# One decoder layer: the input norm applied after the input projection, and another order of products in the delta-rule answer

**Trace summary.** The page is one execution under the profiler, slowest core; times in us unless marked ns, Lnnn a source line. Parts: engine busy times, 40 slices in busy tenths (PEclk is TensorE's granted clock), DMA queues, the critical chain, the costliest instruction groups (busy, mean ns, idle before and its releaser), DMA issues.

```text
span 1335.5 us, 28468 instructions
## 1 busy us (share of the span) xinstructions
PE 1320.1 (99%) x11525; PEld 1290.6 (97%) x11525; DVE 830.4 (62%) x1184; ACT 681.6 (51%) x974; POOL 116.5 (9%) x227
## 2 busy tenths in 40 slices
PE   8999999999999999999999999999999999999998
PEld 7998999898999999899999999999999999999997
DVE  7888787876969665676555555555555554544443
ACT  6666666664857754664444344444343444344342
POOL 3111101010310000200000000000000024310000
PEclk9999999999999999999999999999999999999999
DMA  8563636364756465456655555555555566675552
GB/s 247 159 190 112 202 114 201 114 206 127 227 174 201 147 194 185 134 173 206 183 178 179 182 181 181 179 182 178 184 178 183 179 195 199 206 246 185 180 180 91
DMA packets 227976, 238.31 MB, mean 178 GB/s; under 512 B 11507, under 2 KB 221718, under 8 KB 227628
## 3 DMA queue, kind: packets, MB, share of 16 engines
q1 hardware_dynamic: 220628, 218.86, 53.3%
q0 software_dynamic: 7264, 18.24, 4.9%
HBM read 225.55 MB, written 11.74 MB: 178 GB/s over the span
## 4 chain that ended last, share of the span: by engine, by line
PE 91%; DVE 6%; ACT 2%; issue 1%; POOL 0%; DVEq 0%; ACTq 0%; POOLq 0%
PE ps L692 27%; PE ps L693 27%; PE ps L694 27%; PE ps L762 2%; DVE w_lo L1800 1%; DVE conv L1980 1%; ACT w_hi L1284 1%; PE ps L837 1%; PE ps L720 0%; PE ps L985 0%; PE ps L922 0%; PE ps L904 0%; PE ps L872 0%; DVE Ss L2154 0%; PE ps L847 0%
## 5 line engine op out<-in xcount | busy, mean ns | idle before, releaser
L1800 DVE TENSOR_TENSOR w_lo<-raw,w_hi 128x1024 fp32r<-128x1024 f32 x408 | 500.0, 1227 | 418.0 <-ACT w_hi L1284 417.4
L1284 ACT ACTIVATE w_hi<-raw 128x1024 fp32r<-128x1024 f32 x408 | 431.1, 1060 | 526.6 <-PE ps L694 515.0
L692 PE MATMUL ps<-act_hi,w_hi 128*128 128x264 f32 x2232 | 644.1, 289 | 0.1
L693 PE MATMUL ps<-act_lo,w_hi 128*128 128x264 f32 x2232 | 633.3, 284 | 0.0
L694 PE MATMUL ps<-act_hi,w_lo 128*128 128x264 f32 x2232 | 632.5, 283 | 0.0
L692 PEld LDWEIGHTS ps<-act_hi,w_hi 128*128 128x128 f32 x2232 | 420.1, 188 | 6.5 <-issue 3.6
L693 PEld LDWEIGHTS ps<-act_lo,w_hi 128*128 128x128 f32 x2232 | 420.5, 188 | 1.4
L694 PEld LDWEIGHTS ps<-act_hi,w_lo 128*128 128x128 f32 x2232 | 419.2, 188 | 0.0
L693 PE MATMUL ps<-hid_lo,w_hi 128*128 128x264 f32 x696 | 197.8, 284 | 0.0
L692 PE MATMUL ps<-hid_hi,w_hi 128*128 128x264 f32 x696 | 197.7, 284 | 0.0
L694 PE MATMUL ps<-hid_hi,w_lo 128*128 128x264 f32 x696 | 197.6, 284 | 0.0
(11 more groups left out here) (428 smaller groups left out, 1055.7 us busy)
## 6 DMA issues: line engine op xcount, KB each, us to landing
raw<-in_w_in_dram SPq DMA_DIRECT2D x112, 512.0 KB, 3.7
raw<-in_w_gate_dram SPq DMA_DIRECT2D x88, 512.0 KB, 3.6
raw<-in_w_up_dram SPq DMA_DIRECT2D x88, 512.0 KB, 3.6
raw<-in_w_down_dram SPq DMA_DIRECT2D x88, 512.0 KB, 3.5
raw<-in_w_out_dram SPq DMA_DIRECT2D x32, 512.0 KB, 3.5
out_dram<-Ss POOLq DMA_DIRECT2D x12, 512.0 KB, 5.4
Ss<-in_state_gdn_dram POOLq DMA_DIRECT2D x8, 512.0 KB, 6.1
xtok<-in_x_prompt_dram SPq DMA_DIRECT2D x2, 1024.0 KB, 6.0
```

The costliest lines, as they stand in the source:

```text
L692: pe.matmul(out, wh, x_hi[:, kk], start=(kk == begin), stop=False)
L693: pe.matmul(out, wh, x_lo[:, kk], start=False, stop=False)
L1284: return act.activation(out, in_, f, **kw)
L1800: tt(w_lo[:, slot], raw[:, slot], w_hi[:, slot].bitcast(F32), sub).then_inc(lo_done, 1)
```

**Starting point.**

| | before |
|---|---|
| time, median of 3 | 1336.69 us |
| profiled execution's own time / span | 1337.02 / 1335.5 us |
| TensorE matmul busy | 1320.1 us (99%) |
| VectorE busy | 830.4 us (62%) |
| ScalarE busy | 681.6 us (51%) |
| chain that ended last | TensorE 91%, VectorE 6%, ScalarE 2%, issue 1% |
| granted TensorE clock | 0.999 |

**Computes.**

```python
h = rmsnorm(x, g_mix_pre)                     # per token: x * rsqrt(mean(x*x) + eps) * gain
proj = einsum('bld,de->ble', h, w_in)         # one input projection for all head groups
...
# gated delta rule, per head and chunk of 128 tokens; two chunks in the prompt
A = where(strict, bi * einsum('bhtd,bhsd->bhts', ki, ki) * gam, 0.0)
rhs = concatenate([bi * vi, bi * ki * exp(b)[..., None]], axis=-1)
sol = triangular_solve(eye + A, rhs, lower=True, unit_diagonal=True)
u = sol[..., :DV] - einsum('bhtd,bhde->bhte', sol[..., DV:], S)
o = einsum('bhtd,bhde->bhte', qi * exp(b)[..., None], S) + einsum('bhts,bhse->bhte', qk, u)
S_new = exp(b[..., -1])[..., None, None] * S + einsum('bhsd,bhse->bhde', ki * exp(b[..., -1:] - b)[..., None], u)
...
x = x + rmsnorm(mix, g_mix_post)              # then the gated feed-forward part and its residual
```

**Modification.** The row norm is no longer multiplied into the input. The turned input goes straight, times the gain, into `act_hi` and `act_lo`; the norm is spread by one matmul ahead of chunk 5 of the opening and kept in `rbc`, and VectorE multiplies each finished accumulator pair of the input projection by it, in place, before ScalarE empties the pair (28 pairs). The turning order mixes the two halves of the prompt, the row squares move behind the first splits on ScalarE, and the first `w_hi` split comes behind the first four `act_hi` tiles.

In the delta rule the odd chunk's answer was inverse times values, plus (minus inverse times keys) times state. It is now inverse times (values less keys times state): `kbe` times state at `hp` 26, a VectorE subtraction, the inverse at 27, the outputs and the state at 28 in place of 27.

```diff
+TURNS = [(0, 0), (0, 1), (0, 2), (1, 0), (0, 3), (1, 1), (1, 2), (1, 3)]
...
+            def spread_norm():
+
+                pe.wait_ge(n_dve, 4)
+                pe.wait_ge(x_ss, 2)
+                pe.wait_ge(raw_cp, 5)
+                pe.matmul(ps[:, RBC_BANK, RBC0:RBC0 + T], ones[:, :], norm_mv[:, :], start=True, stop=True).then_inc(n_pe, 1)
...
             def gate_columns():
...
-                        last = pe.matmul(ps[32 * j:32 * j + 32, GATE_BANK, 0:T], gw[:, 4 * i + j], hF[:, 4 * i + j],
+                        last = pe.matmul(ps[32 * j:32 * j + 32, GATE_BANK, 0:T], gw[:, 4 * i + j], xT[:, 4 * i + j],
                                          start=(i == 0), stop=(i == 3))
                 last.then_inc(st_pe, 1)
...
                 if hp == 24:
                     pe.wait_ge(mx["t"], 12 * n + 12)
                     for j in range(2):
-                        pe.matmul(ps[:, 4, j * P:j * P + P], TT[:, 2 * j, :], vb[:, 2 * j, :], start=True, stop=True)
-                    for j in range(2):
-                        last = pe.matmul(ps[:, 5, j * P:j * P + P], kbe[:, 2 * j + 1, :], TT[:, 2 * j + 1, :],
+                        last = pe.matmul(ps[:, 4, j * P:j * P + P], TT[:, 2 * j, :], vb[:, 2 * j, :],
                                          start=True, stop=True)
                     last.then_inc(mx["u0"], 1)
...
@@ -955,12 +952,17 @@
                 if hp == 26:
                     pe.wait_ge(mx["s1c"], n + 1)
                     for j in range(2):
-                        o = ps[:, 4, 256 + j * P:256 + j * P + P]
-                        pe.matmul(o, TT[:, 2 * j + 1, :], vb[:, 2 * j + 1, :], start=True, stop=False)
-                        last = pe.matmul(o, nwT[:, j, :], S[:, j, 0, :], start=False, stop=True)
+                        last = pe.matmul(ps[:, 4, 256 + j * P:256 + j * P + P], kbe[:, j, :], S[:, j, 0, :],
+                                         start=True, stop=True)
                     last.then_inc(mx["u1"], 1)
                 if hp == 27:
-                    pe.wait_ge(mx["u1c"], n + 1)
+                    pe.wait_ge(mx["u1c"], 2 * n + 1)
+                    for j in range(2):
+                        last = pe.matmul(ps[:, 5, j * P:j * P + P], TT[:, 2 * j + 1, :], vb[:, 2 * j + 1, :],
+                                         start=True, stop=True)
+                    last.then_inc(mx["u1"], 1)
+                if hp == 28:
+                    pe.wait_ge(mx["u1c"], 2 * n + 2)
                     for j in range(2):
                         pe.matmul(ps[:, 5, 256 + j * P:256 + j * P + P], k_end[:, 2 * j + 1, :], u[:, 2 * j + 1, :],
                                   start=True, stop=True)
...
+            for i, (t, q) in enumerate(TURNS):
+                if (t, q) == (1, 2):
+                    pe.wait_ge(raw_cp, 1)
+                if (t, q) == (1, 3):
+                    pe.wait_ge(x_ss, 1)
+                turn_raw(t, q)
+                if i == 3:
+                    turn_gains()
+            pe.wait_ge(raw_cp, 3)
             for c in range(OPEN_C):
+                if c == 0:
+                    pe.wait_ge(gain_in, 1)
                 if c == 1:
-                    pe.wait_ge(x_ss, COPIED)
+                    pe.wait_ge(raw_cp, 6)
+                if c == 5:
+                    spread_norm()
                 open_chunk(c)
...
             for q in range(4):
-                split(q // 2, 2 * q % RING, first=q < 2)
+                if q:
...
+                act.wait_ge(gain_in, 1)
...
+                for k in range(4 * q, 4 * q + 4):
+                    A(act_hi[:, k], xT[:, k], scale=params[:, G_MIX_PRE + k:G_MIX_PRE + k + 1]).then_inc(xn_hi, 1)
...
-                for k in range(4 * q, 4 * q + 4):
-                    act.wait_ge(n_dve, 5 if k == 0 else q + 6)
-                    A(act_hi[:, k], hF[:, k], scale=params[:, G_MIX_PRE + k:G_MIX_PRE + k + 1]).then_inc(xn_hi, 1)
+                    split(0, 0, first=True)
                 split(q // 2, 2 * q % RING + 1, first=q < 2)
...
+                if q in (1, 2):
+                    row_squares(q - 1)
+                if q == 2:
+                    act.wait_ge(x_ss, 6)
+                    A(xss[:, 1, 0:2], xss[:, 0, 0:2], ACT.Ln, scale=1.0 / D, bias=eps).then_inc(x_ss, 1)
+                    act.wait_ge(x_ss, 7)
+                    A(xss[:, 3, 0:2], xss[:, 1, 0:2], ACT.Exp, scale=-0.5).then_inc(x_ss, 1)
...
             def acc_ready(g):
-                act.wait_ge(pe_used, 7 if isinstance(g, int) and g == 0 else 4 * g + 4)
+                act.wait_ge(scaled, g + 1)
...
                 if pos == 12:
                     act.wait_ge(mx["u0"], n + 1)
                     A(u[:, 0:4:2, :], quad(4)[:, 0:2]).then_inc(mx["u0c"], 1)
-                    A(nwT[:, :, :], quad(5)[:, 0:2], scale=-1.0).then_inc(mx["u0c"], 1)
                     act.wait_ge(mx["s1"], n + 1)
                     A(S[:, :, 0, :], quad(6)[:, 0:2]).then_inc(mx["s1c"], 1)
                 if pos == 13:
-                    act.wait_ge(mx["u1"], n + 1)
-                    A(u[:, 1:4:2, :], quad(4)[:, 2:4]).then_inc(mx["u1c"], 1)
-                finish(pos, n)
-
-            def finish(pos, n):
-
-                if pos == 13:
+                    act.wait_ge(mx["u1"], 2 * n + 2)
+                    A(u[:, 1:4:2, :], quad(5)[:, 0:2]).then_inc(mx["u1c"], 1)
...
+                if pos == out_pos:
                     act.wait_ge(mx["so"], n + 1)
                     A(oT[:, :, 0:L], ps[:, 6, :].rearrange("p (j t) -> p j t", j=2)).then_inc(mx["oc"], 1)
...
+            def scale_group(g, par):
+
+                dve.wait_ge(pe_used, 7 if isinstance(g, int) and g == 0 else 4 * g + 4)
+                tt(acc(par), acc(par), rbc[:, :].unsqueeze(1).broadcast_to([P, 2, T]), mul).then_inc(scaled, 1)
...
-            raw_copy(1, 1)
-            norm_diagonal(1)
-            dve.wait_ge(n_pe, 4)
-            dve.tensor_copy(params[:, 0:112], ps[:, PAR_BANK, 0:112]).then_inc(gain_in, 1)
-            dve.wait_ge(n_pe, 5)
-            dve.wait_ge(raw_cp, 7)
-            scale_columns(slice(0, 1), 1)
-            scale_columns(slice(1, 4), 3)
+            for t, q in TURNS[0:4]:
+                raw_copy(t, q)
+            dve.wait_ge(n_pe, 7)
...
+            for t, q in TURNS[4:6]:
+                raw_copy(t, q)
...
             for q in range(4):
-                if q > 1:
-                    dve.wait_ge(x_ss, COPIED - 3 + q)
-                if q:
-                    scale_columns(slice(4 * q, 4 * q + 4), 4)
+                if q == 3:
+                    dve.wait_ge(x_ss, 8)
+                    for t in range(2):
+                        tsc(norm_mv[:, t * P:t * P + P], ident, xss[:, 3, t:t + 1], None, mul).then_inc(n_dve, 1)
...
                 lo(2 * q + 1, 2 * q % RING + 1)
...
+            dve.wait_ge(n_pe, 12)
+            dve.tensor_copy(rbc[:, :], ps[:, RBC_BANK, RBC0:RBC0 + T]).then_inc(n_dve, 1)
...
-                    tt(kbe[:, :, :], quad(6), up4(F_BETAEXP), mul).then_inc(mx["tm"], 1)
                 if pos == 3:
+                    dve.wait_ge(mx["eb"], n + 1)
+                    dve.wait_ge(mx["kb"], n + 1)
+                    tt(kbe[:, 0:2, :], kb[:, 1:4:2, :], eb[:, 1:4:2, :], mul).then_inc(mx["tm"], 1)
...
+                if pos == 12:
+                    dve.wait_ge(mx["u1"], 2 * n + 1)
+                    tt(vb[:, 1:4:2, :], vb[:, 1:4:2, :], quad(4)[:, 2:4], sub).then_inc(mx["u1c"], 1)
...
-                if pos == 13:
+                if pos == 14:
                     dve.wait_ge(mx["so"], n + 1)
...
                     for j in range(2):
                         stt(S[:, j, 1, :], S[:, j, 0, :], pair[:, F_EEND, 2 * j + 1:2 * j + 2],
                             quad(5)[:, 2 + j], mul, add).then_inc(mx["s2"], 1)
-                if pos == 14:
...
             def round_(r, kind, mixer, fin, ahead=lambda pos: None):
                 for pos in range(SLOTS):
+                    if pos == 0:
+                        scale_group(4 * r - 1, 1)
+                    elif pos % 4 == 0:
+                        scale_group(4 * r + pos // 4 - 1, (pos // 4 - 1) % 2)
                     ahead(pos)
                     lo(SLOTS * r + pos + AHEAD, (pos + AHEAD) % RING)
                     mixer(pos)
...
                 if pos == 6:
                     dve.wait_ge(st_pe, 2)
-                    dve.tensor_copy(bab[:, :], ps[:, GATE_BANK, 0:T]).then_inc(st_dve, 1)
+                    dve.wait_ge(n_dve, 5)
+                    tt(bab[:, :], ps[:, GATE_BANK, 0:T], rbc[:, :], mul).then_inc(st_dve, 1)
...
+                if pos in (7, 8, 12):
+                    g = (7, 8, 12).index(pos)
+                    scale_group(g, g % 2)
                 lo_at(pos)
```

More of the change, by code:

```diff
@@ L77 @@
 OPEN_C = 8
-SS_BANK, SUM_BANK, PAR_BANK, RBC_BANK, GATE_BANK = 3, 1, 6, 5, 5
-S_DONE, R_DONE, COPIED = 4, (5, 8), 10
+SS_BANK, SUM_BANK, PAR_BANK, RBC_BANK, GATE_BANK = 6, 7, 0, 4, 5
```

(90 more changed lines are left out.)

**After the run.** New time over old: 1.0188, so slower.

The changed kernel takes 1361.80 us (median of four runs, 1361.47 to 1363.03) against 1336.82 us (the kernel before with a fourth run; 1336.69 with three): the ratio is 1.0188, with a 95% interval of 1.0176 to 1.0201. It is 25 us slower.

What follows compares the result with a forecast made beforehand. TensorE was taken to bound the kernel, busy 1320.1 of 1335.5 us. Terms: 1336.7 - 1.8 (opening) + 0.5 (spread matmul) - 2.4 (inverse times keys) + 1.4 (new waits) = 1334.4; predicted 1334.2 us, range 1331.2 to 1338.0.

Steps and rivals of the forecast that it cites:

- The multiplications ahead of the evacuations: Input projection: 28 in-place scalings, some 0.65 us each, on VectorE, which has slack in most stretches; no term of their own.
- new waits: TensorE, over four delta rounds: about 1.4 us allowed, for later outputs shifting ScalarE's output square and the next pair's squares.
- the outputs, one half position later: Delta rule: with the sum at `hp` 30 staying, ScalarE's output square and next pair's squares shift by over 1 us.
- The opening: Start of kernel: first product near 14.1 us instead of 15.32, second set about 15.4 instead of 17.22; 1.8 us off.
- the spread matmul: Opening: the matmul spreading the norm now stands in TensorE's busy stream and costs 0.5 us.
- Inverse times keys: Delta rule, L946: this product disappears from TensorE, saving 2.4 us over four rounds.
- late evacuations: Slower case: they eat the opening's gain, outputs shift 1.5 us per round, waits over 6 us; about 1339 us; slower 0.08.

**Why the prediction was wrong.**

The main cause of the 25 us: 28 evacuations on ScalarE now wait for a multiplication that VectorE does late, and the work behind them in ScalarE's program order reaches TensorE late. With the multiplications left out the kernel took 1335.4 us; with the same work on VectorE but no wait for it, 1337.5; with them in place, 1361.8. With three of the multiplications put earlier in VectorE's order, in the delta rounds, it took 1350.4, and with three more of them earlier, in the HGRN2 rounds and at the end of the last one, 1341.1 against 1336.5.

- **The multiplications ahead of the evacuations were put at nothing, because VectorE has slack in most stretches: this is the step that failed.** The prediction named the order, but gave it no term of its own; its 1.4 us of new waits were for later outputs. The load is indeed cheap: 28 multiplications without the wait cost 2 us. What counts is when VectorE gets to one. The accumulators were finished, and VectorE was in 2.9 us of convolution taps; ScalarE sat idle for 2.66 us, and the copy that TensorE needed next stood behind the evacuation. That made three waits of 2.8 to 2.9 us in TensorE (8.5 us). The same pattern made most of 4.5 us at the HGRN2 outer products, 2.7 more at the gate products and most of 1.4 more ahead of the first delta round. The new waits were allowed 1.4 us in all; these four are 17.1, of which 1.7 stayed with the same work on VectorE and no wait for it (1.1 at the outer products, 0.6 ahead of the first delta round).
- **What a wait costs beyond its length was left out.** At five of the waits the granted clock stood near 0.50 for a while, up to 1.7 us lost each time, at most 8.6 us in all. The Trainium skill, page "TensorE: Matmul & The Clock Gate", section "What's actually happening", says that the clock has two levels, and that how busy the engine has been of late decides which is passed; the trace agrees, with 0.50 (1.2 GHz) and 1.00 (2.4 GHz) in stretches of two microseconds, and TensorE without work from 124.50 to 127.28, the clock still at 1.00 from 124 to 126 and at a mean of 0.78 from 126 to 128, where it first fell.
- **The wrong place was watched.** The forecast expected the outputs, one half position later, to push ScalarE's squares behind them by over 1 us, and with them TensorE's sum over the squares. With the new order of the answer alone the two squares came 0.7 and 0.2 us later, the kernel took 1336.3 us against 1336.5, and the wait for the squares stayed at 0.5. That wait had been misread: it stands ahead of the first delta round, where no output comes before it.
- **The opening, 1.8 us sooner, less 0.5 for the spread matmul: right in direction, a little too large.** The first product came at 14.51 us (forecast 14.1, before 15.32), and the second set of eight products 1.57 us sooner (17.22 to 15.65). At the end of the opening, with the spread matmul in the stream, 0.9 us are left, in place of 1.3.
- **Inverse times keys, 2.4 us less: mis-sized.** From the answer's first product to the sum it is 0.24 us in the round read in full, and 1.0 from there to the sum of the fourth. The two products at the first stop had cost 0.44 (0.81 us from stop to resumption with them, 0.37 without), so 1.8 and not 2.4 in all; the answer now has one more stop between weight products, and in the round read its copy came 0.15 late.
- **The sum.** 1336.8 + 17.1 (waits) + at most 8.6 (clock) - 0.9 (opening with the spread matmul) - 1.0 (delta rule) = at most 1360.6, against 1361.8. The rest of at least 1.2 us was not traced. The forecast itself, 1334.2, lies 0.2 below its own sum of 1334.4, without a reason given.

The forecast named late evacuations as the way to a slower time, but priced that at 1339 us, by shifts of 1.5 us in each round. What would have shown it lay in the kernel before: the convolution taps at position 11 (of a round's chunks 0 to 15) stand ahead of the new multiplication in VectorE's order, and the copy of the answer stands behind the evacuation in ScalarE's. In the timeline of the kernel before the evacuation began at 122.17 us, while VectorE was in these taps:

```profile
121.25 2.91 DVE L1980 SCALAR_TENSOR_TENSOR conv<-xraw,convw,conv 128x288 f32<-128x288 f32 x6
```

They end at 124.16. With the 0.65 us that the forecast took for a multiplication behind them, the evacuation could start at about 124.8, some 2.6 us later than it did; the gap measured in the changed kernel is 2.66.

**What to carry to other kernels.**

Before an engine is put between TensorE and the engine that empties its accumulators, look up what stands ahead of it in that engine's order at that moment, and what stands behind the evacuation in the other's. The mean load says nothing of it: here a load of 20 us (28 x 0.71) cost 2, and its place in the order 24. If the operation must be there, issue it as soon as its input is done, ahead of longer work that nobody waits for; moving six of 28 gave back 21 of 25 us.

**What the runs showed of the hardware.**

- A wait of TensorE costs more than its length when the clock falls behind it, in the changed kernel by up to 1.7 us each time. With the multiplications in place and the old order of the answer, one such spell ran from 198 to 206 us at 0.70, 0.50, 0.50 and 0.59 and lost up to 3.4. Which wait is followed by a fall is not settled by its length: the wait of 1.9 us ahead of the first delta round is followed by none in the profile of the changed kernel, and by one in that with the multiplication ahead of the taps, although VectorE's order is the same in both up to there. In stretches of two microseconds, first the changed kernel, then the other:

```profile
74.00:76.00 2.00, 2.00 (x17) 1.97 (x16) 1.94 (x6) 1.97 (x3) 0.00 (x0) 1.00 1.00 234
```

```profile
74.00:76.00 2.00, 2.00 (x10) 1.91 (x9) 1.95 (x5) 1.98 (x2) 0.18 (x1) 0.60 0.92 244
76.00:78.00 2.00, 2.00 (x11) 2.00 (x11) 1.71 (x5) 1.96 (x4) 0.00 (x0) 0.54 1.02 293
```

  Executions of one and the same program differ too: with the old order of the answer they took 1359.7 us at a mean granted clock of 0.995 and 1365.3 at 0.990. So removing the three waits of 8.5 us gave back 9.1 us between the two profiled executions, which both had five spells, and 11.4 between the medians. What decides a fall was not tried.
- ScalarE takes its work strictly in program order: the product for `u` had ended 3.8 us before the copy ran at 126.82, behind the evacuation. The Trainium skill, page "TensorE: Matmul & The Clock Gate", table at the head, gives ScalarE and VectorE strictly first-in, first-out queues; the trace agrees.
- A float32 product of 128 columns in a group costs about 0.22 us here (0.44 for two), less than the 0.30 that the group's busy time divided by its count gave (2.4 us for eight).
